# Summing the four tiles of a modulation part in one PSUM bank, in a two-layer hybrid trunk on one Trainium2 core

## The chip, the core and the metric

The kernel runs on one core of one Trainium2 chip. Its engines are TensorE (PE, with its weight loads shown apart as PEld), VectorE (DVE), ScalarE (ACT), GpSimd (POOL) and SyncE (SP), which issues the weight transfers. The metric is the device time of one execution in microseconds (us), the median of several runs. Everything is 32-bit.

## What is computed

Two layers of a diffusion trunk are applied to 128 prompt tokens and 128 latent tokens, which share all weights (D = 2048). What matters here is the modulation: each layer turns two conditioning vectors (one for the prompt, one for the latent) into six vectors of 2048, and these scale, shift and gate the activations.

```
mod = silu(c) @ w_ada[l] + b_ada[l]                  # (2, 6 * 2048), w_ada[l] is 2048 x 12288, 100 MB
sh_a, sc_a, g_a, sh_f, sc_f, g_f = split(mod, 6)     # the six parts
h = rmsnorm(x, ng[0]) * (1 + sc_a) + sh_a
attention, gated convolution, RWKV-7 mixing of h; output projection
x = x + g_a * rmsnorm(o, ng[1])
h = rmsnorm(x, ng[2]) * (1 + sc_f) + sh_f
x = x + g_f * rmsnorm(swiglu(h), ng[3])
```

Parts 0 and 1 (`sh_a`, `sc_a`) are needed at the start of a layer, parts 2 to 5 only after its RWKV mixing.

## The kernel before

**Weights.** SP streams all weights through eight slots `rawW` of 512 KB, one chunk each. A chunk's load waits until the chunk eight places before it is used (`chunk_used`, which PE counts up), so the order of PE's work sets when transfers start. For the large products ACT rounds a chunk to `hiW`, DVE makes the rest `loW`, and PE takes three products per block. The chunks of `w_ada` go to PE as they are.

**Modulation.** A part of 2048 columns is made in four tiles of 512 columns. A tile is 8 chunks, 16 blocks k of 128 rows. `ada_chunks` (L864) multiplies each block by `csR`, in which the two columns of block k stand at `2*k`; 32 columns from there are the stationary operand, so the two wanted sums come out in the first two of 32 rows and the other 30 are not used. Block k goes to rows `32*(k%4)` of the bank, so four strips hold partial sums. When a tile is done, three steps follow, here called **eviction**, **turn** and **scatter**: DVE copies the bank (128x512) to `rows`; PE multiplies `rows` by the constant `C_SELT` (`turn_rows` L874, four products of 128x2), which adds the strips and puts columns on partitions; DVE copies 8 numbers per partition into `modT`. PE waits for the eviction (`rr_v` in the mixing, `rows_out` elsewhere), DVE for the turn (`rp_T`, `ada_post`).

**Where the tiles are made.** Parts 0 and 1 of layer 0 are made ahead of everything, in a loop (`ada`, L880). Parts 0 and 1 of layer 1 are made in layer 0's channel mixer: PE's `block_with_ada` (L1222) has one tile in each of the blocks j = 1 to 8, and its turn in the block after. Parts 2 to 5 of a layer are made during its RWKV mixing, one part in each of the four passes f = 0 to 3 (PE L1035, DVE L1576), 8 passes in all. A pass handles two of eight heads and is a long chain over all engines, and the modulation chunks stand in PE's order where PE would wait:

- **Head:** DVE mixes and forms `rkv`, `kk`, `ksq` (L1581 to L1594); PE makes the low-rank products (`xwa,wS`, L1045, which wait for ACT's `gS` L578), ACT the sigmoids (L583), DVE the running sums (L1602) and scaled operands. Tile 0 of the part (8 chunks, bank 7) is multiplied at the very start of the pass; DVE's L1596 evicts it between `ksq` and the running sums. Six chunks of tile 1 follow.
- **Masks:** PE L1076, DVE L1647, the last two chunks of tile 1.
- **Levels:** `levels` (PE L1093, DVE L1667) runs for v = 0, 1, 2 and in each for w = 0, 1. A step is PE `X,tmp` (waits for POOL's `tmp`, L826, and DVE's `X`), ACT's copy to `U` (named `ga`), PE `ga,X` and `X,ga`, DVE's update of `X` (L1677, in the first step L1673). After each step PE has one or two chunks of tile 2. The turns of tiles 0 and 1 stand ahead of those chunks in w = 0 of v = 0 and v = 1 (L1118).
- **States:** L1140 to L1184; the turn of tile 2 stands ahead of the product `be,AE` (L1153), and the chunks of tile 3 in between.
- **Tail:** mean and variance, gating, and the turn of tile 3 (L1190) ahead of the next pass.

Of the kernel before, what the change touches and what calls it, by code (L numbers as in the profile page):

```python
# [17 lines left out]
F32 = mybir.dt.float32  # L18
# [54 lines left out]
C_SELT = C_SIN + P  # L73
C_ONE = C_SELT + 2
C_HALF = C_ONE + P
# [13 lines left out]
def constants():  # L89
    c = np.zeros((P, C_ALL), np.float32)  # L90
    i = np.arange(P)
    same = lambda b: (i[:, None] // b == i[None, :] // b).astype(np.float32)
    c[:, C_ID:C_ID + P] = np.eye(P)
    c[:, C_BO:C_BO + P] = same(RH)
    c[:, C_BM:C_BM + P] = same(RH) / RH
    for n in range(LEVELS):
        both = same(1 << n) - same(2 << n)
        c[:, C_LV + n * HALF:C_LV + (n + 1) * HALF] = np.concatenate([both[:HALF, :HALF]] * 2)
    c[:, C_I2:C_I2 + HALF] = np.concatenate([np.eye(HALF)] * 2)
    s, t = i[:, None], i[None, :]  # L100
    for d, (excl, incl) in enumerate([(s < t, s <= t), (s > t, s >= t)]):
        c[:, C_TRI + d * 256:C_TRI + d * 256 + P] = excl
        c[:, C_TRI + d * 256 + P:C_TRI + (d + 1) * 256] = incl
    half = HD // 2
    inv = (np.float32(1.0) / (np.float32(10000.0) ** (np.arange(0, half, 2, dtype=np.float32) / np.float32(half))))
    ar = (i // 64).astype(np.float32)[:, None] * inv
    ac = (i % 64).astype(np.float32)[:, None] * inv
    ang = np.concatenate([ar, ar, ac, ac], axis=-1).astype(np.float32)
    sign = np.repeat(np.array([-1, 1, -1, 1], np.float32), 32)
    c[:, C_COS:C_COS + P] = np.cos(ang)  # L110
    c[:, C_SIN:C_SIN + P] = np.sin(ang) * sign
    for row in range(P):
        if row % 32 < 2:
            c[row, C_SELT + row % 32] = 1
    c[:, C_ONE:C_ONE + P] = 1
    c[:, C_HALF] = -0.5
    return c


def hybrid_trunk(nc, A, O):  # L120
    ctx = ExitStack()
    with ctx:
# [25 lines left out]
        s0bd = sb("s0bd", [P, 2, P])  # L148
        csR = sb("csR", [P, 64])
        mixF = sb("mixF", [P, 12, 256])  # L150
# [26 lines left out]
        with ExitStack() as ph:  # L177
            uT = sb("uT", [P, 14, 2, 130], F32, ph)
            with ExitStack() as ph2:
# [22 lines left out]
                X = sb("X", [P, 2, 4, P], F32, ph2)  # L202
                rows3 = sb("rows3", [P, 2, NW], F32, ph2)
                Vt = sb("Vt", [P, 2, P], F32, ph2)
# [73 lines left out]

        AB_BANK = (((4, 5), (6, 0)), ((1, 2), (3, 4)))

# [118 lines left out]
        def _(act):  # L399
# [300 lines left out]
            act.wait_ge(cs_done, 4)  # L700
            csv = csR[:, 0:2 * KT].rearrange("p (k c) -> p c k", c=2)
            act.activation(csv, bank[0][:, 0:2 * KT].rearrange("p (g k) -> p g k", g=2), ACT.Copy).then_inc(cs_done, 1)
# [134 lines left out]
        def _(pe):  # L837
# [25 lines left out]

            def ada_chunks(q, c0, c1, b, k0=None):  # L864

                for c in range(c0, c1):
                    pe.wait_ge(raw_full[c % SLOTS], q * 8 + 16 * (c // SLOTS + 1))
                    for n in range(2):
                        k = 2 * c + n if k0 is None else k0 + 2 * (c - c0) + n
                        strip = 32 * (k % 4)  # L870
                        e = mm(bank[b][strip:strip + 32, :], csR[:, 2 * k:2 * k + 32], rawW[:, c % SLOTS, n], k < 4, k >= KT - 4)
                    e.then_inc(chunk_used, 1)

            def turn_rows(rows, b):  # L874

                for j in range(4):
                    e = mm(bank[b][:, 2 * j:2 * j + 2], rows[:, j * P:(j + 1) * P], con[:, C_SELT:C_SELT + 2])
                return e

# [152 lines left out]
            def rwkv(l):  # L1032
                pe.wait_ge(u_v, l * 3 + 3)
                settle(pe)
                for f in range(FT):  # L1035
# [3 lines left out]

                    ada_chunks(qa, 0, 8, 7)  # L1040
                    pe.wait_ge(lr_act, l + 1)
# [15 lines left out]

                    pe.wait_ge(rr_v, it * 4 + 1)
                    ada_chunks(qa + 2, 0, 6, 7)
                    pe.wait_ge(rw_sig, it + 1)  # L1060

                    for d in range(2):
# [15 lines left out]
                        e.then_inc(rw_A, 1)  # L1078
                    ada_chunks(qa + 2, 6, 8, 7)

# [12 lines left out]
                    def levels(n, m, v, first=False):  # L1093


                        for w in range(2):
# [10 lines left out]
                            for d in range(2):  # L1107
# [9 lines left out]
                                e.then_inc(lv_XM, 1)  # L1117
                            if w == 0 and v < 2:  # L1118
                                pe.wait_ge(rr_v, it * 4 + v + 1)
                                turn_rows(rows3[:, v], 5).then_inc(rp_T, 1)  # L1120
                            if w == 1 and first:

                                pe.wait_ge(rw_bg, it + 1)
                                pe.wait_ge(rr_v, it * 4 + 2)
                                for d in range(2):
# [6 lines left out]
                            c0 = (0, 1, 2, 3, 4, 6, 8)[2 * v + w]  # L1132
                            ada_chunks(qa + 4, c0, (0, 1, 2, 3, 4, 6, 8)[2 * v + w + 1], 4)

# [5 lines left out]
                    for half, (ready, done) in enumerate(((rw_Rs, rw_S1), (rw_R2, rw_SA))):  # L1140
# [8 lines left out]
                        e.then_inc(done, 1)  # L1149
                        ada_chunks(qa + 6, 4 * half, 4 * half + 2, 3)  # L1150
                        if half == 0:
                            pe.wait_ge(rr_v, it * 4 + 3)
                            turn_rows(rows3[:, 0], 5).then_inc(rp_T, 1)  # L1153
                            pe.wait_ge(rw_S1s, it + 1)
# [8 lines left out]
                            e.then_inc(rw_W2, 1)  # L1163
                            ada_chunks(qa + 6, 2, 4, 3)

# [17 lines left out]
                    e.then_inc(rw_ST, 1)  # L1183
                    ada_chunks(qa + 6, 6, 8, 3)  # L1184
                    pe.wait_ge(rw_y, it + 1)
                    mm(bank[2][:, 0:256], blkm, yy[0]).then_inc(rw_mean, 1)
                    pe.wait_ge(rw_y2, it + 1)
                    mm(bank[2][:, 256:512], blkm, yy[1]).then_inc(rw_var, 1)
                    pe.wait_ge(rr_v, it * 4 + 4)
                    turn_rows(rows3[:, 1], 5).then_inc(rp_T, 1)  # L1190

            def ffn(l):
# [29 lines left out]
                def block_with_ada(j):  # L1222

                    for i in range(FFN_CHUNKS):
# [111 lines left out]
        def _(dve):  # L1336
# [18 lines left out]

            mod = modT[:].rearrange("p m k g -> p (m k g)")

            def ada(q, i, a):
# [199 lines left out]
            def rwkv(l):  # L1558
# [17 lines left out]
                for f in range(FT):  # L1576
# [90 lines left out]
                    def levels(n, m, v, first=False):  # L1667
                        for w in range(2):
# [19 lines left out]
                            if w == 0 and v < 2:  # L1688
# [24 lines left out]
                    tile_done(qa + 6)  # L1713
                    dve.tensor_copy(rows3[:, 1], bank[3][:]).then_inc(rr_v, 1)
                    if f == FT - 1:
# [12 lines left out]
                       ALU.subtract).then_inc(rw_lo, 1)  # L1728
                    dve.wait_ge(rp_T, it * 4 + 4)
                    R.mark(dve.tensor_copy(mod[:, bass.ds(f * 32 + 88, 8)], bank[5][:, 0:8]))  # L1730
                    R.sync()

            def ffn(l):
# [41 lines left out]
                def block_with_ada(j):  # L1775
# [17 lines left out]
                    for n in range(4):  # L1793
# [4 lines left out]
                        else:  # L1798
                            low(j, 20 + 2 * n, 22 + 2 * n)
                        if n == 0 and ada_in(l, j - 1):  # L1800
                            dve.wait_ge(ada_post, 8 + (j - 1))
                            S.mark(dve.tensor_copy(mod[:, (j - 2) * 8:(j - 1) * 8], bank[7][:, 0:8]))
                        dve.wait_ge(chunk_used, place(l, j, 2 * CPT + 2 * n + 1) + 1 + SLOTS)
                        add_down(n, first=j == 1)
                    if ada_in(l, j):
                        dve.wait_ge(chunk_used, place(l, j, FFN_CHUNKS - 1) + 3 + SLOTS)
# [144 lines left out]
```

## Time and profile before

| | |
|---|---|
| median of 3 runs | 2952.3 us (2951.86 to 2954.18) |
| the profiled execution's own time | 2961.25 us |
| its span, first to last instruction | 2959.5 us |
| PE busy | 2797.1 us, 95% of the span |
| PEld, DVE, ACT, POOL busy | 73%, 54%, 37%, 4% |
| mean granted TensorE clock | 0.968 of full |
| HBM read | 595.28 MB, 202 GB/s over the span |

The span is a sequence of stages with different limits. In the large products PE is always busy and whatever PE does not do shortens the span. In the mixing passes (356 to 651 us and 1803 to 2101 us) PE, DVE, ACT and POOL wait for each other in turn, and an instruction counts only if it stands in the chain at that place. The granted clock is 1.00 or 0.50: the two levels of TensorE's clock, 2.4 and 1.2 GHz.

### The profile page before, as it was taken

The page shows a single profiled execution, that of the slowest core. Times are in us where ns is not written, and L with a number is a line of the kernel's source. Part 1 is how long each engine was busy: PE and PEld are TensorE (multiplying, and loading weights), DVE is VectorE, ACT ScalarE, POOL GpSimd, SP SyncE. Part 2 cuts the span into 40 slices and gives each one's busy share as a digit, 9 for nine tenths or more (in the row PEclk, how much of TensorE's full clock was granted, in tenths as well). Part 3 has the DMA queues.
Part 4 walks back from the last instruction along what each step waited for, and adds up shares of the span by engine and source line. Part 5 has one row for each costly group of instructions (what it writes and reads, how often), then busy time and mean ns, then how long its engine had stood idle before and what let it go on. Part 6 is the DMA issues. An engine that isn't in the chain of part 4 may idle for free. (4 is left out here: it accounts for less than half of the span.)

```text
span 2959.5 us, 43417 instructions
## 1 busy us (share of the span) xinstructions
PE 2797.1 (95%) x17443; PEld 2168.0 (73%) x17443; DVE 1603.2 (54%) x2132; ACT 1105.2 (37%) x1493; POOL 130.8 (4%) x201
## 2 busy tenths in 40 slices
PE   6899988899899999999989998888989999999998
PEld 1588755568777777777878886555778888888887
DVE  0466555545655555555565755555455555555556
ACT  0344422224433333333444442222344444444443
POOL 0000011110000000000000002111000000000000
PEclk9999988899999999999999998998999999999999
DMA  9765676656477777777655555666636666666663
GB/s 363 269 188 147 205 242 225 228 187 192 123 235 234 234 233 241 242 237 225 187 160 149 162 155 202 230 230 229 205 123 191 191 189 192 191 192 191 190 188 128
DMA packets 317567, 601.11 MB, mean 203 GB/s; under 512 B 23216, under 2 KB 29320, under 8 KB 317128
## 3 DMA queue, kind: packets, MB, share of 16 engines
q1 hardware_dynamic: 310064, 594.99, 63.3%
q10 hardware_dynamic: 7320, 3.51, 0.5%
q8 instruction: 136, 2.23, 0.3%
q14 instruction: 47, 0.39, 0.0%
HBM read 595.28 MB, written 3.15 MB: 202 GB/s over the span
## 5 line engine op out<-in xcount | busy, mean ns | idle before, releaser
L1773 DVE TENSOR_TENSOR loW<-rawW,hiW 128x1024 fp32r<-128x1024 f32 x484 | 593.1, 1225 | 614.4 <-ACT hiW L669 614.1
L839 PE MATMUL bank<-hiW,actH 128*128 128x512 f32 (+1 forms) x2304 | 900.5, 391 | 4.3 <-DVE loW L1449 2.2
L839 PE MATMUL bank<-hiW,actL 128*128 128x512 f32 (+1 forms) x2304 | 890.9, 387 | 0.0
L839 PE MATMUL bank<-loW,actH 128*128 128x512 f32 (+1 forms) x2304 | 890.6, 387 | 0.0
L669 ACT ACTIVATE hiW<-rawW 128x1024 fp32r<-128x1024 f32 x484 | 513.0, 1060 | 829.8 <-PE bank L839 797.0
L839 PEld LDWEIGHTS bank<-hiW,actH 128*128 128x128 f32 x2304 | 433.5, 188 | 113.5 <-issue 21.1
L839 PEld LDWEIGHTS bank<-hiW,actL 128*128 128x128 f32 x2304 | 433.4, 188 | 88.7
L839 PEld LDWEIGHTS bank<-loW,actH 128*128 128x128 f32 x2304 | 433.8, 188 | 86.2 <-issue 1.0
L839 PE MATMUL bank<-rawW,csR 128*32 128x512 f32 x1536 | 271.6, 646 | 27.8 <-DMA rawW<-in_w_ada 27.2
L1449 DVE TENSOR_TENSOR loW<-rawW,hiW 128x1024 fp32r<-128x1024 f32 (+1 forms) x160 | 182.1, 1149 | 128.1 <-ACT hiW L508 127.7
L839 PE MATMUL bank<-hiW,ffH 128*128 128x512 f32 x640 | 251.1, 392 | 0.0
L508 ACT ACTIVATE hiW<-rawW 128x1024 fp32r<-128x1024 f32 (+1 forms) x160 | 157.5, 1003 | 249.2 <-PE bank L839 157.3
L839 PE MATMUL bank<-hiW,ffL 128*128 128x512 f32 x640 | 249.2, 389 | 0.0
L839 PE MATMUL bank<-loW,ffH 128*128 128x512 f32 x640 | 249.0, 389 | 0.0
L1346 DVE TENSOR_TENSOR loW<-rawW,hiW 128x1024 fp32r<-128x1024 f32 x108 | 131.3, 1224 | 119.1 <-ACT hiW L405 118.2
L405 ACT ACTIVATE hiW<-rawW 128x1024 fp32r<-128x1024 f32 x108 | 113.3, 1059 | 127.5 <-PE bank L839 127.5
L839 PEld LDWEIGHTS bank<-rawW,csR 128*32 128x32 f32 x1536 | 43.7, 114 | 145.9 <-DMA rawW<-in_w_ada 95.5
L839 PEld LDWEIGHTS bank<-hiW,ffH 128*128 128x128 f32 x640 | 120.1, 188 | 31.1 <-issue 5.0
L839 PEld LDWEIGHTS bank<-hiW,ffL 128*128 128x128 f32 x640 | 120.1, 188 | 25.3
L839 PEld LDWEIGHTS bank<-loW,ffH 128*128 128x128 f32 x640 | 120.2, 188 | 24.5
L1677 DVE TENSOR_TENSOR X<-X,bank 128x512 f32<-128x512 f32 x80 | 55.0, 687 | 130.2 <-PE bank L839 130.2
L1760 DVE TENSOR_TENSOR o<-o,bank 128x512 f32<-128x512 f32 x160 | 102.1, 679 | 7.4 <-PE bank L839 7.4
(272 smaller groups left out, 2359.9 us busy)
## 6 DMA issues: line engine op xcount, KB each, us to landing
rawW<-in_w_ada SPq DMA_DIRECT2D x384, 512.0 KB, 6.2
rawW<-in_w_gate SPq DMA_DIRECT2D x176, 512.0 KB, 3.7
rawW<-in_w_up SPq DMA_DIRECT2D x176, 512.0 KB, 3.7
rawW<-in_w_down SPq DMA_DIRECT2D x176, 512.0 KB, 3.7
rawW<-in_w_in SPq DMA_DIRECT2D x144, 512.0 KB, 3.6
rawW<-in_w_out SPq DMA_DIRECT2D x64, 512.0 KB, 3.7
rawW<-in_w_in SPq DMA_DIRECT2D x16, 160.0 KB, 2.3
x<-in_x_prompt SPq DMA_DIRECT2D x1, 1024.0 KB, 7.2
```

The lines of the kernel that those rows point to most:

```text
L405: act.activation(hiW[:, c % LEAD, :, 0:width], rawW[:, c % SLOTS, :, 0:width], ACT.Copy).then_inc(hi_ready, 1)
L508: act.activation(hiW[:, i % LEAD, :, 0:width], rawW[:, i % SLOTS, :, 0:width], ACT.Copy).then_inc(hi_ready, 1)
L669: act.activation(hiW[:, i % LEAD], rawW[:, at % SLOTS], ACT.Copy).then_inc(hi_ready, 1)
L839: return pe.matmul(out, a, b, start=start, stop=stop, skip_group_check=True)
L1346: TT(loW[:, slot, :, 0:width], rawW[:, slot, :, 0:width], hiW[:, c % LEAD, :, 0:width].bitcast(F32), ALU.subtract).then_inc(lo_ready, 1)
L1449: TT(loW[:, slot, :, 0:width], rawW[:, slot, :, 0:width], hiW[:, i % LEAD, :, 0:width].bitcast(F32), ALU.subtract).then_inc(lo_ready, 1)
L1677: TT(X[:, d], X[:, d], bank[2 + d][:].rearrange("p (s t) -> p s t", s=4), ALU.add).then_inc(lv_X, 1)
L1760: e = dve.tensor_copy(out, made) if first else TT(out, out, made, ALU.add)
L1773: TT(loW[:, slot], rawW[:, slot], hiW[:, i % LEAD].bitcast(F32), ALU.subtract).then_inc(lo_ready, 1)
```

## The change

The four tiles of a part are summed in one bank. `csR` now holds each block's two columns between six zeros on either side, 14 columns per block; a tile a takes 32 columns from `14*k + 6 - 2*a`, so its sums come out in rows `2a` and `2a+1` of the strip, and of the first eight rows the others receive zeros. Only the first four products of tile 0 start the bank. After tile 3 there is one eviction, one turn (`turn_part`, 128x8 instead of 128x2) and one scatter (`part_in`, 128x32 with a reordering). In the mixing all four tiles use bank 5, so a mask product moves from bank 5 to bank 7 (`AB_BANK`) and the turn goes to bank 4. The loop ahead of layer 0 keeps a turn per tile.

```diff
-C_ONE = C_SELT + 2
+C_ONE = C_SELT + 8
...
-        csR = sb("csR", [P, 64])
+        csR = sb("csR", [P, KT * 14 + 32])
...
-        AB_BANK = (((4, 5), (6, 0)), ((1, 2), (3, 4)))
+        AB_BANK = (((4, 7), (6, 0)), ((1, 2), (3, 4)))
...
-            def ada_chunks(q, c0, c1, b, k0=None):
+            def ada_chunks(q, c0, c1, b, k0=None, a=0):
...
-                        e = mm(bank[b][strip:strip + 32, :], csR[:, 2 * k:2 * k + 32], rawW[:, c % SLOTS, n], k < 4, k >= KT - 4)
+                        w = 14 * k + 6 - 2 * a
+                        e = mm(bank[b][strip:strip + 32, :], csR[:, w:w + 32], rawW[:, c % SLOTS, n], k < 4 and a == 0, k >= KT - 4)
...
+            def turn_part(rows, b):
+
+                for j in range(4):
+                    e = mm(bank[b][:, 8 * j:8 * j + 8], rows[:, j * P:(j + 1) * P], con[:, C_SELT:C_SELT + 8])
                 return e
...
-                    ada_chunks(qa, 0, 8, 7)
+                    ada_chunks(qa, 0, 8, 5, a=0)
...
-                    pe.wait_ge(rr_v, it * 4 + 1)
-                    ada_chunks(qa + 2, 0, 6, 7)
+                    ada_chunks(qa + 2, 0, 6, 5, a=1)
...
-                            if w == 0 and v < 2:
-                                pe.wait_ge(rr_v, it * 4 + v + 1)
-                                turn_rows(rows3[:, v], 5).then_inc(rp_T, 1)
...
                         if half == 0:
-                            pe.wait_ge(rr_v, it * 4 + 3)
-                            turn_rows(rows3[:, 0], 5).then_inc(rp_T, 1)
...
-                    pe.wait_ge(rr_v, it * 4 + 4)
-                    turn_rows(rows3[:, 1], 5).then_inc(rp_T, 1)
+                    pe.wait_ge(rr_v, it + 1)
+                    turn_part(rows3, 4).then_inc(rp_T, 1)
...
                             if i == 5:
-                                pe.wait_ge(rows_out, 2 + 8 + (j - 1))
-                            ada_chunks(0, at + 1, at + 3, 6, 4 * (i // 6))
-                        if i == 2 * CPT - 1 and ada_in(l, j - 1):
-                            turn_rows(rows1[:, 0], 7).then_inc(ada_post, 1)
+                                pe.wait_ge(rows_out, 2 + 8 + (j - 1) // 4)
+                            ada_chunks(0, at + 1, at + 3, 6, 4 * (i // 6), a=(j - 1) % 4)
+                        if i == 2 * CPT - 1 and ada_in(l, j - 1) and j % 4 == 1:
+                            pe.wait_ge(rows_out, 2 + 8 + j // 4)
+                            turn_part(rows1[:, 0], 7).then_inc(ada_post, 1)
...
+            def part_in(part, b):
+
+                return dve.tensor_copy(modT[:, part].rearrange("p (a j) g -> p j a g", a=4),
+                                       bank[b][:, 0:32].rearrange("p (j a g) -> p j a g", j=4, a=4))
...
-                    tile_done(qa)
-                    dve.tensor_copy(rows3[:, 0], bank[7][:]).then_inc(rr_v, 1)
...
-                                tile_done(qa + 2)
-                                dve.tensor_copy(rows3[:, 1], bank[7][:]).then_inc(rr_v, 1)
...
-                                dve.wait_ge(rp_T, it * 4 + v + 1)
-                                R.mark(dve.tensor_copy(mod[:, bass.ds(f * 32 + v * 8 + 64, 8)], bank[5][:, 0:8]))
...
-                    tile_done(qa + 4)
-                    dve.tensor_copy(rows3[:, 0], bank[4][:]).then_inc(rr_v, 1)
...
-                    dve.wait_ge(rp_T, it * 4 + 3)
-                    R.mark(dve.tensor_copy(mod[:, bass.ds(f * 32 + 80, 8)], bank[5][:, 0:8]))
...
-                    dve.tensor_copy(rows3[:, 1], bank[3][:]).then_inc(rr_v, 1)
+                    dve.tensor_copy(rows3[:], bank[5][:]).then_inc(rr_v, 1)
...
-                    dve.wait_ge(rp_T, it * 4 + 4)
-                    R.mark(dve.tensor_copy(mod[:, bass.ds(f * 32 + 88, 8)], bank[5][:, 0:8]))
+                    dve.wait_ge(rp_T, it + 1)
+                    R.mark(part_in(f + 2, 4))
```

On PE, between the first and the second step of the levels (v = 0), before: `X,tmp` is a step's first product, `con,rows` the turn, `rawW,csR` a chunk.

```order
L839 MATMUL bank<-X,tmp 64x64 [waits lv_C,lv_X]
L839 MATMUL bank<-X,tmp 64x64 x7
L839 MATMUL bank<-con,rows 128x2 [waits rr_v]
L839 MATMUL bank<-con,rows 128x2 x3
L839 MATMUL bank<-rawW,csR 32x512 [waits raw_full0]
L839 MATMUL bank<-rawW,csR 32x512
L839 MATMUL bank<-X,tmp 64x64 [waits lv_C,lv_X]
```

The same place with the change:

```order
L839 MATMUL bank<-X,tmp 64x64 [waits lv_C,lv_X]
L839 MATMUL bank<-X,tmp 64x64 x7
L839 MATMUL bank<-rawW,csR 32x512 [waits raw_full0]
L839 MATMUL bank<-rawW,csR 32x512
L839 MATMUL bank<-X,tmp 64x64 [waits lv_C,lv_X]
```

The turn and its wait for the eviction are gone; the chunk and the second step's `X,tmp` follow directly. The place in v = 1 changes in the same way.

On PE in the states, before: `sigaa,X` and `be,AE` are two products of the chain.

```order
L839 MATMUL bank<-sigaa,X 64x64 x7
L839 MATMUL bank<-rawW,csR 32x512 [waits raw_full0]
L839 MATMUL bank<-rawW,csR 32x512
L839 MATMUL bank<-rawW,csR 32x512 [waits raw_full1]
L839 MATMUL bank<-rawW,csR 32x512
L839 MATMUL bank<-con,rows 128x2 [waits rr_v]
L839 MATMUL bank<-con,rows 128x2 x3
L839 MATMUL bank<-be,AE 64x64 [waits rw_S1s,rw_bv]
```

With the change:

```order
L839 MATMUL bank<-sigaa,X 64x64 x7
L839 MATMUL bank<-rawW,csR 32x512 [waits raw_full0]
L839 MATMUL bank<-rawW,csR 32x512
L839 MATMUL bank<-rawW,csR 32x512 [waits raw_full1]
L839 MATMUL bank<-rawW,csR 32x512
L839 MATMUL bank<-be,AE 64x64 [waits rw_S1s,rw_bv]
```

Here too the turn of tile 2 is gone, and `be,AE` follows the two chunks of tile 3.

On DVE in the head of a pass, before (`ksq` is the last step of the mix, `cs` the running sums):

```order
L1594 TENSOR_TENSOR ksq<-kk 128x256 [waits fsteps]
L1596 COPY rows<-bank 128x512 [waits chunk_used]
L1598 MEMSET cs 128x4
L1602 SCALAR_TENSOR_TENSOR cs<-con,sigaa 128x128 [waits rw_sig]
L1602 SCALAR_TENSOR_TENSOR cs<-con,sigaa 128x128 x3
```

With the change (its lines are numbered otherwise):

```order
L1600 TENSOR_TENSOR ksq<-kk 128x256 [waits fsteps]
L1602 MEMSET cs 128x4
L1606 SCALAR_TENSOR_TENSOR cs<-con,sigaa 128x128 [waits rw_sig]
L1606 SCALAR_TENSOR_TENSOR cs<-con,sigaa 128x128 x3
```

The eviction between `ksq` and the running sums is gone, and with it DVE's wait for the chunks of tile 0.

## Rows read from the trace of the kernel before

**Rows 1.** Busy by stretch: us, then each engine's busy us, clock, DMA share, GB/s.
```profile
356.00:651.00 295.00, 257.04 (x3387) 171.74 (x3386) 156.73 (x345) 79.30 (x169) 51.88 (x86) 0.88 0.67 229
770.00:1440.00 670.00, 670.00 (x3107) 526.50 (x3106) 358.08 (x368) 260.18 (x266) 0.00 (x0) 1.00 0.73 230
```
**Rows 2.** All instructions on the tile rows: PE's turns (ns min/median/max).
```profile
L839 PE MATMUL bank<-con,rows x384: 164/251/372, 39.4 to 2095.3; 128*128 128x2 f32 x192
```
**Rows 3.** Timeline, channel mixer of layer 0, a turn and what follows it.
```profile
924.24 0.95 PE L839 MATMUL bank<-con,rows 128*128 128x2 f32 x8
...
925.04 0.49 PE L839 MATMUL bank<-hiW,ffH 128*128 128x512 f32 x1
```
**Rows 4.** Timeline, layer 0, f = 1, levels, v = 0: start us, us, engine, line.
```profile
455.70 1.58 POOL L826 TENSOR_TENSOR tmp<-AC,con 128x256 f32<-128x256 f32 x2 [1.94 <-PE bank L839]
...
456.30 1.86 PE L839 MATMUL bank<-con,rows 128*128 128x2 f32 x8
456.41 0.42 DVE L1673 TENSOR_TENSOR X<-X,bank 128x256 f32<-128x256 f32 x1 [0.43 <-PE bank L839]
...
458.09 1.92 PE L839 MATMUL bank<-rawW,csR 128*32 128x512 f32 x4
...
459.94 1.98 PE L839 MATMUL bank<-X,tmp 64*64 64x64 f32 x32
```
**Rows 5.** Busy by stretch: levels of f = 0, a dip, levels of f = 1.
```profile
382.60:394.20 11.60, 11.43 (x248) 8.98 (x247) 6.37 (x14) 2.73 (x6) 5.03 (x8) 1.00 0.34 106
451.70:461.90 10.20, 10.20 (x94) 8.29 (x95) 2.97 (x9) 0.98 (x2) 3.98 (x6) 0.50 0.23 79
454.30:469.00 14.70, 14.59 (x247) 11.36 (x246) 6.23 (x14) 2.73 (x6) 4.31 (x6) 0.74 0.23 70
```
**Rows 6.** Timeline, layer 0, f = 1, levels, v = 1.
```profile
469.11 1.05 PE L839 MATMUL bank<-con,rows 128*128 128x2 f32 x8
470.09 1.05 PE L839 MATMUL bank<-rawW,csR 128*32 128x512 f32 x4
```
**Rows 7.** Timeline, layer 0, f = 1, states.
```profile
484.64 0.77 ACT L628 ACTIVATE be<-bank 64x256 f32<-64x256 f32 x2 [3.43 <-PE bank L839]
...
485.52 1.05 PE L839 MATMUL bank<-con,rows 128*128 128x2 f32 x8
486.50 0.68 PE L839 MATMUL bank<-be,AE 64*64 64x64 f32 x16
```
**Rows 8.** Timeline, layer 0, from f = 1 to the head of f = 2.
```profile
502.43 1.05 PE L839 MATMUL bank<-rawW,csR 128*32 128x512 f32 x4 [0.24 <-DMA rawW<-in_w_ada]
...
502.66 0.29 ACT L578 ACTIVATE gS<-wg 96x128 f32<-96x128 f32 x1
...
503.41 1.13 PE L839 MATMUL bank<-xwa,wS 32*128 32x256 f32 x8
...
506.55 0.84 ACT L583 ACTIVATE sigaa<-bank,col 128x256 f32<-128x256 f32 x2
...
507.18 0.68 DVE L1596 COPY rows<-bank 128x512 f32<-128x512 f32 x1
...
507.79 0.41 DVE L1602 TENSOR_TENSOR_SCAN cs<-con,sigaa 128x128 f32<-128x128 f32 x1
```
**Rows 9.** DMA queue, 486 to 521 us: packets, MB, share of 16 engines.
```profile
q1 hardware_dynamic: 6331, 12.22, 98.3%
```
**Rows 10.** Timeline, layer 0, from f = 2 to the head of f = 3.
```profile
577.02 1.13 PE L839 MATMUL bank<-xwa,wS 32*128 32x256 f32 x8 [0.50 <-issue]
...
580.16 0.84 ACT L583 ACTIVATE sigaa<-bank,col 128x256 f32<-128x256 f32 x2
...
581.76 0.41 DVE L1602 TENSOR_TENSOR_SCAN cs<-con,sigaa 128x128 f32<-128x128 f32 x1
```
**Rows 11.** All instructions on modT: scatter, and the nearest 128x32 operation.
```profile
L1383 DVE TENSOR_TENSOR modT<-modT,col x8: 181/191/193, 108.1 to 2104.5; 128x32 f32<-128x32 f32 x8
...
L1730 DVE COPY modT<-bank x8: 157/158/159, 428.6 to 2101.0; 128x8 f32<-128x8 f32 x8
```

More of the change, by code:

```diff
@@ L112, in constants @@
     for row in range(P):
-        if row % 32 < 2:
+        if row % 32 < 8:
             c[row, C_SELT + row % 32] = 1
@@ L202, in hybrid_trunk @@
                 X = sb("X", [P, 2, 4, P], F32, ph2)
-                rows3 = sb("rows3", [P, 2, NW], F32, ph2)
+                rows3 = sb("rows3", [P, NW], F32, ph2)
                 Vt = sb("Vt", [P, 2, P], F32, ph2)
@@ L700, in _ @@
             act.wait_ge(cs_done, 4)
-            csv = csR[:, 0:2 * KT].rearrange("p (k c) -> p c k", c=2)
+            csv = csR[:, 0:14 * KT].rearrange("p (k c) -> p c k", c=14)[:, 6:8]
             act.activation(csv, bank[0][:, 0:2 * KT].rearrange("p (g k) -> p g k", g=2), ACT.Copy).then_inc(cs_done, 1)
@@ L877, in turn_rows @@
                     e = mm(bank[b][:, 2 * j:2 * j + 2], rows[:, j * P:(j + 1) * P], con[:, C_SELT:C_SELT + 2])
+                return e
+            def turn_part(rows, b):
+                for j in range(4):
+                    e = mm(bank[b][:, 8 * j:8 * j + 8], rows[:, j * P:(j + 1) * P], con[:, C_SELT:C_SELT + 8])
                 return e
@@ L1078, in rwkv @@
                         e.then_inc(rw_A, 1)
-                    ada_chunks(qa + 2, 6, 8, 7)
+                    ada_chunks(qa + 2, 6, 8, 5, a=1)
                     pe.wait_ge(rw_m, it * 2 + 2)
@@ L1132, in levels @@
                             c0 = (0, 1, 2, 3, 4, 6, 8)[2 * v + w]
-                            ada_chunks(qa + 4, c0, (0, 1, 2, 3, 4, 6, 8)[2 * v + w + 1], 4)
+                            ada_chunks(qa + 4, c0, (0, 1, 2, 3, 4, 6, 8)[2 * v + w + 1], 5, a=2)
                     for v in range(LEVELS // 2):
@@ L1149, in rwkv @@
                         e.then_inc(done, 1)
-                        ada_chunks(qa + 6, 4 * half, 4 * half + 2, 3)
+                        ada_chunks(qa + 6, 4 * half, 4 * half + 2, 5, a=3)
                         if half == 0:
-                            pe.wait_ge(rr_v, it * 4 + 3)
-                            turn_rows(rows3[:, 0], 5).then_inc(rp_T, 1)
                             pe.wait_ge(rw_S1s, it + 1)
@@ L1163, in rwkv @@
                             e.then_inc(rw_W2, 1)
-                            ada_chunks(qa + 6, 2, 4, 3)
+                            ada_chunks(qa + 6, 2, 4, 5, a=3)
                     pe.wait_ge(rw_SAs, it + 1)
@@ L1183, in rwkv @@
                     e.then_inc(rw_ST, 1)
-                    ada_chunks(qa + 6, 6, 8, 3)
+                    ada_chunks(qa + 6, 6, 8, 5, a=3)
                     pe.wait_ge(rw_y, it + 1)
@@ L1687, in levels @@
                                 TT(flat(nrm[:]), bank[6][:, 0:256], flat(v_), ALU.mult).then_inc(rw_bv, 1)
-                            if w == 0 and v < 2:
-                                dve.wait_ge(rp_T, it * 4 + v + 1)
-                                R.mark(dve.tensor_copy(mod[:, bass.ds(f * 32 + v * 8 + 64, 8)], bank[5][:, 0:8]))
                     for v in range(LEVELS // 2):
                         levels(it * (2 * LEVELS) + v * 4, it * (2 * LEVELS - 2) + v * 4, v, first=v == 0)
-                    tile_done(qa + 4)
-                    dve.tensor_copy(rows3[:, 0], bank[4][:]).then_inc(rr_v, 1)
                     dve.wait_ge(rw_W2, it + 1)
@@ L1799, in block_with_ada @@
                             low(j, 20 + 2 * n, 22 + 2 * n)
-                        if n == 0 and ada_in(l, j - 1):
-                            dve.wait_ge(ada_post, 8 + (j - 1))
-                            S.mark(dve.tensor_copy(mod[:, (j - 2) * 8:(j - 1) * 8], bank[7][:, 0:8]))
+                        if n == 0 and ada_in(l, j - 1) and j % 4 == 1:
+                            dve.wait_ge(ada_post, 8 + j // 4)
+                            S.mark(part_in(j // 4 - 1, 7))
                         dve.wait_ge(chunk_used, place(l, j, 2 * CPT + 2 * n + 1) + 1 + SLOTS)
                         add_down(n, first=j == 1)
-                    if ada_in(l, j):
+                    if ada_in(l, j) and j % 4 == 0:
                         dve.wait_ge(chunk_used, place(l, j, FFN_CHUNKS - 1) + 3 + SLOTS)
```

1 line of the change is left out of this document (removed).

## The prediction

> **What bounds the kernel now.** I read the busy times by stretch first, to see which stage has which limit. In the channel mixer of layer 0 PE is busy for all of 670 us at clock 1.00: there whatever PE no longer does shortens the span. In the mixing passes PE is busy for 257 of 295 us and no engine or DMA is full, so the limit is a chain through all engines [rows 1]. Next came the instructions on the tile `rows`: a turn is 8 records of PE (4 products of two records each), and 384 records are 48 turns; 8 lie ahead of layer 0, 8 in the channel mixer, 32 in the mixing [rows 2]. Last I read the timeline around each turn and eviction, asking only one thing: when was what follows it on that engine otherwise ready?
>
> **The change part by part.** Of the 40 turns that are not ahead of layer 0, 10 remain: 2 in the channel mixer and 8 in the mixing, each at the end of a part. What goes is:
>
> *Channel mixer, 6 turns.* A turn starts at 924.24 and the next product at 925.04, with PE busy before and behind it [rows 3]: 0.80 us, all on the path since PE is full there. 6 x 0.80 = **4.8 us**. The evictions there are DVE work beside a full PE (DVE 358 of 670 us) and count for nothing; if DVE were late, PE would show idle time, and it shows none [rows 1].
>
> *Levels, v = 0, 8 turns.* The second `X,tmp` needs DVE's `X`, ready at 456.83, and POOL's `tmp`, ready at 457.28; it starts at 459.94, behind the turn (from 456.30 to 458.09) and a chunk [rows 4]. Without the turn the chunk goes from 456.30 to 458.15, later than both, so the turn's whole 1.79 us are on the path. But this place runs at half clock: the granted clock is 0.50 from 451.7 to 461.9 [rows 5]. If that dip keeps its time, 1.79 us of later work, which ran at full clock, moves into it and takes twice its time, and only half, 0.9 us, is won. If the dip is tied to the work, all 1.79 is won. A turn at full clock takes 0.98 [rows 6]; 7 of the 8 passes have the dip here, f = 0 of layer 0 does not (clock 1.00 [rows 5]). I take 1.0 each, near the lower end, because nothing shows that the dip would end earlier: 8 x 1.0 = **8.0 us**, between 7.2 and 13.5.
>
> The Trainium skill ("TensorE: Matmul & The Clock Gate", section LDWEIGHTS) gives a weight load a time by its columns alone, 107 ns for 128 columns. By that rule the 8 loads of a turn are an estimated 0.85 us at either clock, and this term would be 6.8 us and the predicted time 2926.2. The records of the turns run from 164 to 372 ns [rows 2], longer by more than a factor of two, so the rows decide.
>
> *Levels, v = 1, 8 turns.* From 469.11 to 470.09, ahead of a chunk that is followed by the next `X,tmp`, at full clock [rows 6]: 8 x 0.98 = **7.8 us**.
>
> *States, 8 turns.* `be,AE` needs ACT's `be`, ready at 485.41; the turn holds PE from 485.52 to 486.50 [rows 7]. That is 0.98 us of the chain in every pass, but not of every pass's end. From 486 to 521 us the DMA queue is 98.3% busy [rows 9], 12.22 MB in 35 us, 1.5 us for a chunk. It catches up with slots that the states set free in a bunch, and the last chunk of the next pass's tile 0 comes at 502.43, so PE starts `xwa,wS` at 503.41 although ACT's `gS` was there at 502.95 [rows 8]. A saturated queue does not deliver earlier because slots come free 1 us earlier. So this gain counts in full only in f = 3, behind which there is no tile 0: 2 x 0.98 = **2.0 us**.
>
> *Junctions between passes, 6.* Here the states' gain and the head's eviction come together. In the first, PE has no slack; the sigmoids end at 507.39, and the running sums start at 507.79, behind the eviction from 507.18 [rows 8]. Without eviction they start behind the sigmoids: 0.40 us won. In the next, PE was idle for 0.50 us ahead of `xwa,wS`, so that product can come 0.50 earlier, and from the sigmoids' end at 581.00 to the sums at 581.76 are another 0.76 [rows 10]: 1.26 us won. I take their mean, 0.83: 6 x 0.83 = **5.0 us**, between 2.4 (all like the first) and 9.5 (0.98 of the turn and 0.6 of the eviction, if transfers hold nothing back).
>
> *What is added.* The wider scatter stands between a pass's last DVE step and the next pass's first. It was 0.16 us for 128x8; an addition of 128x32 takes 0.19 [rows 11]: 8 x 0.03, **0.3 us** lost. The turn with 8 columns for 2 is dominated by its weight loads and gets no price. The chunk products keep form and count. The other evictions (v = 0, states, tail) and scatters stand on DVE ahead of waits for PE and hide there. New waits: `turn_part` waits for its eviction exactly where the last turn did; behind it are the next tile 0 and, in f = 3, the output projection, as before.
>
> **The sum** is 4.8 + 8.0 + 7.8 + 2.0 + 5.0 - 0.3 = 27.3 us. The profiled execution took 2961.25 us and would take 2933.9. The median of the runs shown is 9 us below it, 0.3%, too little to scale a term, so the same 27.3 us give **2925.0 us**. With the terms' ends the gain is 24 to 38 us, 2914 to 2928.
>
> **The rivals.** *(1) The clock stays low longer.* Turns kept PE busy in the dip, where PE is busy for 10.20 of 10.20 us [rows 5]; with less of such work the clock may rise later. The levels took 11.60 us at clock 1.00 and 14.70 at 0.74, which is 7.6 us at half clock: 3.1 us lost, 0.41 per us of half clock [rows 5]. If the dip lasted to the states, from 461.9 to 484.6, that would be 22.7 x 0.41 = 9.3 us in each of 8 passes, 74 in all: about 2999 us, slower than before. It decides from 27.3 / 8 / 0.41 = 8.3 us more of half clock per pass. Against it: what moves up in the turn's place is PE work too, and f = 0 goes through the same levels at 1.00. The Trainium skill says in the same page (section What's actually happening) that activity is what releases the throttle, which is this rival's rule; the dips behind the thin stretches of PE agree with it, and no run here shows a level without its turn.
>
> *(2) The dips vanish.* The removal shifts all work against the clock's switching. If 7 passes ran like f = 0, each would win 3.1 less the 0.81 us by which its turn was slowed, 2.3 us more: 16 us, about 2909. The one pass without a dip speaks for it, seven against it.
>
> *(3) Another wait takes the turn's place in the levels.* If POOL's `tmp` or DVE's `X` were later than shown, the 15.8 us of both levels would go: about 2941. Against it: at v = 0 there is 0.87 us between POOL's end and the new start of `X,tmp` [rows 4].
>
> *(4) The passes are paced by the transfers*, so that less work on PE and DVE does nothing in them. Then 4.8 + 2.0 us remain, 2945.5 us. For it: the queue is full from 486 to 521 [rows 9]; against it: over the whole mixing the DMA share is 0.67 [rows 1].
>
> **How the numbers follow.** A measurement of this kernel tells about 0.2%, 5.9 us, from no change. Chances: forecast 0.72, rival 1 0.07 (0.05 slower, 0.02 cancelling the gain), rival 2 0.08, rival 3 0.07, rival 4 0.06 (half of it within 0.2%). Faster: 0.72 + 0.08 + 0.07 + 0.03 = 0.90; same 0.05; slower 0.05. The range reaches from rival 2, less 1 us, to rival 3: 2908 to 2941; rivals 1 and 4 lie outside.
>
> **What would show it.** 18 turns instead of 48 (144 records). In the levels `rawW,csR` follows `X,tmp` directly; v = 0 to v = 1 of f = 1 shortens from 14.7 us by 1 to 1.8, with the same 0.26 of clock lost. `xwa,wS` starts right behind the last chunk in all junctions, with PE waiting for DMA ahead of it by about 1 us more than now, and the running sums start directly behind the sigmoids. The channel mixer's blocks without a turn are 0.80 us shorter. I am wrong if the mixing's mean clock falls below 0.85, if `X,tmp` waits for POOL, or if a pass does not shorten by at least 2 us.

## The result and the profile after

The changed kernel takes 2931.2 us, the median of 4 runs (2928.4 to 2933.8), against 2953.2 us for the kernel before (4 runs): a ratio of 0.992, 95% interval 0.991 to 0.994. Forecast were 2925.0 us, between 2908 and 2941. The direction and the range held; 22 us were won where 27.3 were forecast.

Busy time by stretch in the changed kernel, answering to [rows 1] and [rows 5]: the mixing of layer 0, 670 us of its channel mixer, then the half clock in the levels of f = 1 and those levels up to v = 1 (us, then PE, PEld, DVE, ACT and POOL busy, clock, DMA share, GB/s):

```profile
356.00:651.00 295.00, 253.75 (x3346) 166.68 (x3347) 157.89 (x338) 86.31 (x175) 51.73 (x86) 0.91 0.69 236
757.00:1427.00 670.00, 670.00 (x3061) 521.60 (x3060) 354.71 (x357) 260.17 (x266) 0.00 (x0) 1.00 0.70 230
448.30:455.20 6.90, 6.83 (x54) 6.10 (x56) 1.00 (x4) 0.60 (x1) 3.96 (x6) 0.53 0.39 142
452.60:464.40 11.80, 11.63 (x239) 8.79 (x238) 5.57 (x12) 2.73 (x6) 4.27 (x6) 0.88 0.30 91
```

The channel mixer is as full of PE as before. The mixing's clock rose from 0.88 to 0.91. The levels of f = 1 up to v = 1 took 14.70 us at clock 0.74 [rows 5] and now take 11.80 at 0.88.

All instructions on `rows`, answering to [rows 2]: 144 records of PE, the 18 turns that were forecast.

```profile
L839 PE MATMUL bank<-con,rows x144: 172/256/362, 39.3 to 2060.1; 128*128 128x8 f32 x80, 128*128 128x2 f32 x64
```

The same levels in the timeline, answering to [rows 4] and [rows 6]:

```profile
452.62 1.97 PE L839 MATMUL bank<-X,tmp 64*64 64x64 f32 x32
...
453.93 1.58 POOL L826 TENSOR_TENSOR tmp<-AC,con 128x256 f32<-128x256 f32 x2 [2.53 <-PE bank L839]
454.52 1.50 PE L839 MATMUL bank<-rawW,csR 128*32 128x512 f32 x4
454.64 0.42 DVE L1677 TENSOR_TENSOR X<-X,bank 128x256 f32<-128x256 f32 x1 [0.43 <-PE bank L839]
...
455.95 1.15 PE L839 MATMUL bank<-X,tmp 64*64 64x64 f32 x32
...
464.49 1.05 PE L839 MATMUL bank<-rawW,csR 128*32 128x512 f32 x4
465.47 1.15 PE L839 MATMUL bank<-X,tmp 64*64 64x64 f32 x32
```

The chunk products follow `X,tmp` directly, and the next `X,tmp`, at 455.95, waits for neither DVE (done at 455.06) nor POOL (done at 455.51). From the first `X,tmp` to the place of v = 1's turn it was 469.11 - 454.39 = 14.72 us (the first `X,tmp` of before started 1.91 us ahead of the turn of [rows 4]) and is now 464.49 - 452.62 = 11.87: 2.85 us less, of which the turn held 1.79. Forecast were 1 to 1.8 us.

The junction into f = 2, answering to [rows 8]:

```profile
496.69 1.05 PE L839 MATMUL bank<-rawW,csR 128*32 128x512 f32 x4 [0.29 <-DMA rawW<-in_w_ada]
...
497.68 1.13 PE L839 MATMUL bank<-xwa,wS 32*128 32x256 f32 x8
...
500.81 0.84 ACT L583 ACTIVATE sigaa<-bank,col 128x256 f32<-128x256 f32 x2
...
501.68 1.37 DVE L1606 TENSOR_TENSOR_SCAN cs<-con,sigaa 128x128 f32<-128x128 f32 x4 [0.95 <-ACT sigaa L583]
```

As forecast, `xwa,wS` starts right behind the last chunk, PE waits for DMA ahead of that chunk, and the sums start right behind the sigmoids. But this wait did not grow by 1 us: it is 0.29 us, before 0.24 [rows 8]. Over all six junctions the sums started 0.35 to 0.77 us behind the sigmoids before, and start 0.03 us behind them now, once 0.2; from `xwa,wS` to the sums that is 3.1 us less in all.

To see where the time went, the transposes of `ff` serve as milestones: each layer has 88, the first at the start and the last at the end of its channel mixer. Before (ns min/median/max, then first and last start):

```profile
L1199 PE MATMUL bank<-con,ff x88: 270/272/273, 829.3 to 1502.6; 128*128 128x128 f32 x88
L1199 PE MATMUL bank<-con,ff x88: 270/272/273, 2279.1 to 2906.4; 128*128 128x128 f32 x88
```

After:

```profile
L1199 PE MATMUL bank<-con,ff x88: 270/272/273, 816.2 to 1489.6; 128*128 128x128 f32 x88
L1199 PE MATMUL bank<-con,ff x88: 270/272/273, 2241.4 to 2874.7; 128*128 128x128 f32 x88
```

| Stretch (us, from these rows and the spans 2959.5 and 2928.8) | before | after | won |
|---|---|---|---|
| start to channel mixer of layer 0 (holds its mixing) | 829.3 | 816.2 | 13.1 |
| channel mixer of layer 0 | 673.3 | 673.4 | -0.1 |
| to channel mixer of layer 1 (holds its mixing) | 776.5 | 751.8 | 24.7 |
| channel mixer of layer 1 | 627.3 | 633.3 | -6.0 |
| to the end | 53.1 | 54.1 | -1.0 |

The profiled execution of before (2961.25 us) lay 8.0 us above the median of 2953.2, that of the changed kernel 0.5 below its own, so this table's 30.7 us are 8.6 more than the medians' 22.1. Two things are not as forecast. The mixing won 37.8 us, more than the 22.5 us of its terms. And the channel mixers, forecast to win 4.8 us in layer 0 and nothing in layer 1, whose code is not touched, won nothing and lost 6.0.

The products of the channel mixers show the loss at once. All matmuls by shape, before (busy us, mean ns):

```profile
L839 PE MATMUL bank<-loW,actH 128*128 128x512 f32 x2240 | 873.0, 390 | 0.0
...
L839 PE MATMUL bank<-hiW,ffH 128*128 128x512 f32 x640 | 251.1, 392 | 0.0
L839 PE MATMUL bank<-hiW,ffL 128*128 128x512 f32 x640 | 249.2, 389 | 0.0
L839 PE MATMUL bank<-loW,ffH 128*128 128x512 f32 x640 | 249.0, 389 | 0.0
```

And after:

```profile
L839 PE MATMUL bank<-loW,actH 128*128 128x512 f32 x2240 | 872.9, 390 | 0.0
...
L839 PE MATMUL bank<-hiW,ffH 128*128 128x512 f32 x640 | 254.2, 397 | 0.0
L839 PE MATMUL bank<-hiW,ffL 128*128 128x512 f32 x640 | 253.1, 396 | 0.0
L839 PE MATMUL bank<-loW,ffH 128*128 128x512 f32 x640 | 253.0, 395 | 0.0
```

The 1,920 products on `ffH` and `ffL` cost 11.0 us more (760.3 against 749.3), those on `actH` nothing. The 192 on `lastH` and `lastL` behind them went from 389 to 396 ns too.

### The profile page after: what moved, and what is told of

The parts are those of the page before. It is cut to its first block and busy times, and to the rows that moved or that the text cites. A ratio compares the mean times of both kernels' runs of the same rounds, so it can differ in the third digit from the quotient of the medians.

```text
span 2928.8 us, 42861 instructions
## 1 busy us (share of the span) xinstructions
PE 2766.5 (94%) x17203; PEld 2122.1 (72%) x17203; DVE 1583.4 (54%) x2072; ACT 1105.2 (38%) x1493; POOL 130.8 (4%) x201
```

## Experiments

Each kernel was timed beside the kernel before on the same chip; times against the changed kernel's 2931.2 us are across chips, on which the medians of the kernel before go from 2953.1 to 2958.5 us. The half clock "in the levels" is the stretch at clock 0.5 that reaches into the first pair of levels of a pass, as in [rows 5].

### Why the products on ffH and ffL became slower

`con` grew by 6 columns, `csR` by 192 and `rows3` shrank, so the tiles allocated behind them moved. That suggested their place in SBUF, the memory that holds them.

**a1 and a4: the kernel before with 32 bytes ahead of `col`, or ahead of `tmp3` only.**

```diff
+        pad = sb("pad", [P, 8])
         col = sb("col", [P, COLS])
```

> The kernel before with an unused tile of 8 floats (32 bytes a partition) allocated ahead of col, so that every later tile lies 32 bytes higher; nothing else. Before, ffH and ffL begin on a multiple of 64 bytes and their products take 389 ns; after, they begin 32 bytes past one and the products take 395 to 397. Theory (the place of the stationary operand in SBUF): 1,920 products x 6.5 ns = 12.5 us more, about 2966 us, products on ffH and ffL at 395 to 397 ns. Rival (the instructions of the change slow them, not the place): 2953 us within 2, products at 389 ns. In this kernel the tiles of the mixing go from 32 past a multiple of 64 onto one: if the mixing's surplus of 14 us comes from that, the time lies about 14 lower than either.

> The kernel before with 32 unused bytes ahead of tmp3 alone: only the tiles of the recurrent mixing move, from 32 bytes past a multiple of 64 onto one, as they lie in the changed kernel. Theory (the mixing's gain is the work taken out, and shorter stretches at half clock that follow from it): 2953 us within 2, seven stretches at half clock of 10.2 us as before. Rival (the surplus of 14 us in the mixing comes from the place of its tiles): about 2939 us.

a1: 2967.1 us against 2955.8, ratio 1.004 (1.002 to 1.006); the products on `ffL` at a median of 396 ns, 11.3 us lost without any other edit. a4: 2955.8, ratio 1.000 (0.998 to 1.002): the place of the mixing's tiles makes no difference that this interval could show.

**a2, a3 and b1: the changed kernel with 32 bytes ahead of `col`, 32 ahead of `sg`, and 96 ahead of `o`.**

```diff
+            pad = sb("pad", [P, 24], F32, ph)
             o = sb("o", [P, 2, D], F32, ph)
```

> The changed kernel with the same unused 32 bytes ahead of col: ffH and ffL begin on a multiple of 64 bytes again, the tiles of the mixing 32 past one, as in the kernel before. Theory (place): products on ffH and ffL at 389 ns, 12.5 us less, about 2918.5 us. Rival (instructions): 2931 us, products still at 396. If the mixing's surplus comes from the place of its own tiles, it is given back here: some 14 us more than either.

> The changed kernel with 32 unused bytes ahead of sg alone, so that only sg, ff, ffH and ffL move; the mixing's tiles stay where the change put them. Theory (place): products on ffH and ffL at 389 ns, about 2918.5 us whatever the mixing's tiles do, and the two blocks of channel mixing about 6 us shorter each. Rival (instructions): 2931 us.

> The changed kernel with 96 unused bytes ahead of o, so that o, xs, tf, lastH, lastL, sg, ff, ffH and ffL move up and the mixing's tiles stay: ffH begins at a multiple of 128 bytes (and of 1024), lastH too. So far ffH and ffL took 389 ns at a multiple of 128 and 395 to 398 at 32 and 64 past one (a1, a2, a3), and lastH 389 and 396 likewise. Theory (the place counts modulo 128): products back at 389 ns, (1,920 + 192) x 6.5 = 13.7 us less than the changed kernel, about 2917 us. Rival (another modulus, such as 256 to 1024, in which the old places all left 128): still 396, 2931 us. Rival (something else that the instructions of the change bring): 2931 us.

a2: 2935.7 (ratio 0.992, 0.989 to 0.995). a3: 2932.7 (0.992, 0.989 to 0.995). b1: 2927.4 (0.993, 0.990 to 0.996). The products stayed at 396 to 398 ns in a2 and a3 and had a median of 393 in b1. The theory in the form "a multiple of 64, or of 128, bytes" is wrong. What the fast cases had in common was that `ffH` and the weights `hiW` lay a multiple of 512 bytes apart, so the next pair separated the distance from the place.

**e2: the kernel before with 32 bytes ahead of `loW`; e1: the changed kernel with 224 bytes ahead of `o`.**

```diff
+        pad = sb("pad", [P, 8])
         with ExitStack() as over:
             loW = sb("loW", [P, SLOTS, 2, NW], F32R, over)
```

> The kernel before with 32 unused bytes ahead of loW, so that the moving operands hiW and loW and all that lies behind them, ffH and ffL too, go up by 32 bytes, while actH and actL stay. Theory (absolute place of the stationary operand): products on ffH, ffL, lastH and lastL at 395 ns as in the run with 32 bytes ahead of col, those on actH and actL at 390 as before, about 2966 us. Rival (what counts is the distance between the stationary and the moving operand): products on ffH and ffL stay at 389 and the 6,720 of 512 columns on actH and actL go to 395, some 40 us more, about 2993 us. Rival (the place of the moving operand alone): all of them slower, about 3005 us.

> The changed kernel with 224 unused bytes ahead of o: ffH, ffL, lastH and lastL lie exactly 1,024 bytes above their place in the kernel before, where their products took 389 ns, at 128 past a multiple of 1,024 as actH, actL and hiW do. A multiple of 128 alone gave only 393 (median) in the run with 96 bytes. Theory (the place counts to 256 or more bytes): 389 ns again, 2,112 products x 6.5 = 13.7 us less than the changed kernel, about 2918 us, which would beat both kernels. Rival (the old place is fast for another reason): 393 to 396 ns, 2927 to 2931 us.

e2: 2996.2 us against 2958.5, ratio 1.014 (1.011 to 1.016). All matmuls by shape, e2:

```profile
L840 PE MATMUL bank<-loW,actH 128*128 128x512 f32 x2240 | 886.4, 396 | 0.0
L840 PE MATMUL bank<-hiW,actL 128*128 128x512 f32 x2240 | 886.2, 396 | 0.0
...
L840 PE MATMUL bank<-hiW,ffL 128*128 128x512 f32 x640 | 249.3, 389 | 0.0
L840 PE MATMUL bank<-loW,ffH 128*128 128x512 f32 x640 | 249.0, 389 | 0.0
```

`ffH` and `ffL` moved along with the weights and kept 389 ns, although they lie where a1 had them at 396; `actH` and `actL` did not move and became slow. So it is the distance between the stationary operand (`act`, `ff`) and the moving one (the weights `hiW`, `loW`). e1 restores it: 2916.6 us against 2958.5, ratio 0.986 (0.984 to 0.988), the fastest kernel of the study. All matmuls by shape, e1, and its milestones:

```profile
L840 PE MATMUL bank<-hiW,ffL 128*128 128x512 f32 x640 | 249.1, 389 | 0.0
L840 PE MATMUL bank<-loW,ffH 128*128 128x512 f32 x640 | 249.0, 389 | 0.0
```

```profile
L1200 PE MATMUL bank<-con,ff x88: 270/272/273, 814.5 to 1482.1; 128*128 128x128 f32 x88
L1200 PE MATMUL bank<-con,ff x88: 270/272/273, 2236.6 to 2863.9; 128*128 128x128 f32 x88
```

The channel mixer of layer 0 takes 667.6 us, 5.7 less than before; that of layer 1 takes 627.3, as before.

| Kernel | `ffH` - `hiW`, bytes (beyond a multiple of 512) | ns, `ffH`/`ffL` | ns, `actH`/`actL` |
|---|---|---|---|
| before, a4 | 74,752 (0) | 389 | 389 |
| a1 | 74,784 (32) | 395 to 396 | 389 |
| after | 75,552 (288) | 395 to 396 | 389 |
| a2, a3 | 75,584 (320) | 396 to 398 | 389 |
| b1 | 75,648 (384) | 393 | 389 |
| e1 | 75,776 (0) | 389 | 389 |
| e2 | 74,752 (0); for `actH` 480 | 389 | 394 to 396 |

(Distances within a partition, from the allocation; times are medians. Blocks of 128 columns of `ffH` begin 512 bytes apart, so steps beyond 512 can't be told apart.)

### What carries the gain in the mixing

**d1, d2, d3: the changed kernel with one part of the old work put back, its result unused.** d1 has the eviction at the head; d2 the turn, eviction and scatter of v = 0; d3 the turn and scatter of v = 1 and the eviction behind the last level. Of PE's waits for the evictions, d1 and d3 put none back.

```diff
@@ d1, VectorE
+                    tile_done(qa)
+                    dve.tensor_copy(rowsX[:], bank[7][:])
@@ d2, TensorE, levels (d3: v == 1)
+                            if w == 0 and v == 0:
+                                turn_rows(con[:, C_TRI:C_TRI + NW], 4).then_inc(rx_T, 1)
@@ d2, VectorE, levels
+                                tile_done(qa + 2)
+                                dve.tensor_copy(rowsX[:, 0:NW], bank[7][:]).then_inc(rx_v, 1)
...
+                                dve.wait_ge(rx_T, it + 1)
+                                R.mark(dve.tensor_copy(rowsX[:, NW:NW + 8], bank[4][:, 0:8]))
```

> The changed kernel with one part put back: at the head of each pass VectorE waits for the last chunk of the pass's first tile and copies a bank of 128x512 out, as before (its result is not used). Theory (the prediction's term): 0.83 x 6 = 5 us more, about 2936 us, the stretches at half clock in the levels as in the changed kernel. Rival (this eviction also makes TensorE idle long enough to draw out the half clock): 10 to 16 us more, half clock of 10.2 us in the levels. Rival (the scans wait for ScalarE or TensorE anyway): 2931 us.

> The changed kernel with what the first pair of levels had put back: four turn products of 128x2 from constants behind the first level's products, the 128x512 eviction and the scatter of 8 columns on VectorE behind its updates (results not used). Theory (these lie in the stretch at half clock and draw it out): the half clock in the levels is back at 10.2 us and the time is 8 us of the prediction's term and up to 16 us of longer half clock above the changed kernel, 2939 to 2955 us. Rival (additive, no effect on the clock): about 2939 us with half clock of 3.4 to 6.8 us in the levels.

> The changed kernel with what the second pair of levels and the states had put back: four turn products of 128x2 at the second pair, the scatter of 8 columns on VectorE behind its updates, and one 128x512 eviction behind the last level (results not used; the turn of the states itself stays out). Theory: 7.8 us of the prediction's term more, about 2939 us, and no change to the half clock in the first pair of levels, since it lies after it. Rival (this part draws out the half clock): 16 us or more above the changed kernel with half clock of 10.2 us in the levels. Rival (the term is hidden): 2931 us.

d1: 2932.3 us, ratio 0.994 (0.992 to 0.997). d2: 2942.6, ratio 0.997 (0.996 to 0.998). d3: 2940.1, ratio 0.996 (0.995 to 0.997). Against the changed kernel's 2931.2 that is 1.1, 11.4 and 9.0 us (1.3, 11.6 and 9.2 if the gain over the kernel before is compared, chip by chip). The half clock in the levels came back to 10.2 us in five of d2's passes and stayed at 6.8 or less in d1 and d3. So v = 0 costs more than its PE time at full clock, and v = 1 and the head do not touch the clock there. In d1's timeline of this junction the eviction hides:

```profile
493.33 1.13 PE L840 MATMUL bank<-xwa,wS 32*128 32x256 f32 x8
...
496.38 0.68 DVE L1603 COPY rowsX<-bank 128x512 f32<-128x512 f32 x1
496.47 0.84 ACT L584 ACTIVATE sigaa<-bank,col 128x256 f32<-128x256 f32 x2
...
497.34 1.37 DVE L1609 TENSOR_TENSOR_SCAN cs<-con,sigaa 128x128 f32<-128x128 f32 x4 [0.27 <-ACT sigaa L584]
```

It ends 0.28 us ahead of the sums, which wait for the sigmoids. VectorE comes to the head 0.7 us earlier, relative to `xwa,wS`, than in [rows 8] (eviction 3.05 behind its start, before 3.77). In three of the six junctions it does not hide: there the sums start 0.3 to 0.5 us behind the sigmoids, together 1.1 us.

**e3 and f1: of d2's part only the eviction, or only the four turn products.**

> The changed kernel with only the 128x512 eviction of the first pair of levels put back on VectorE, and the wait of TensorE's transposes for it; no turn, no scatter (the copy is not used). All three together cost 11 us with half clock of 10.2 us in five of eight passes. Theory (each of the two engines' extra instructions lies on the chain of the levels, and the half clock follows from the whole): the eviction alone is worth 0.68 x 8 = 5.4 us, about 2936.5 us, with half clock of 6.8 us mostly. Rival (the eviction carries all of it): 2942 us, half clock 10.2 us. Rival (hidden beside TensorE's products, the turn carries it): 2931 us.

> The changed kernel with only the four turn products of 128x2 of the first pair of levels put back on TensorE, from constants; no eviction, no scatter, nothing waits for them (results not used). Turn, eviction and scatter together gave 2942.6 us, the eviction alone 2929.6. Theory (the turn stands between products that wait for it, most of it in the stretch at half clock, and draws that out): about 2939 to 2943 us, half clock of 10.2 us in most passes. Rival (the scatter, which makes VectorE wait for the turn before its next update, carries it): about 2931 us, half clock as in the changed kernel. Rival (only the combination does): in between, about 2935 us.

e3: 2929.6 us, ratio 0.990 (0.989 to 0.992): the eviction is hidden (by its gain over the kernel before, e3 is even 6.8 us faster than the changed kernel, so a comparison across chips can be off by that much). f1: 2944.7 us, ratio 0.997 (0.995 to 0.999): the turn on TensorE carries all of it, 13.5 us across chips and 12.4 by the gains over the kernel before, though nothing waits for its result. Busy time by stretch in f1, answering to the last two lines of the first fence (half clock of f = 1; first `X,tmp` to v = 1), then e3's levels:

```profile
449.10:459.20 10.10, 10.10 (x79) 8.19 (x80) 2.29 (x7) 0.60 (x1) 3.94 (x6) 0.51 0.25 95
452.70:467.20 14.50, 14.39 (x247) 11.11 (x246) 5.56 (x12) 2.73 (x6) 4.26 (x6) 0.77 0.25 71
```

```profile
450.30:462.10 11.80, 11.63 (x239) 8.81 (x238) 6.16 (x13) 2.73 (x6) 4.67 (x7) 0.88 0.32 94
```

And f1's timeline:

```profile
452.75 1.97 PE L839 MATMUL bank<-X,tmp 64*64 64x64 f32 x32
454.66 1.86 PE L839 MATMUL bank<-con 128*128 128x2 f32 x8
456.45 1.92 PE L839 MATMUL bank<-rawW,csR 128*32 128x512 f32 x4
458.31 1.68 PE L839 MATMUL bank<-X,tmp 64*64 64x64 f32 x32
```

The turn takes its old 1.79 us (454.66 to 456.45), and the half clock lasts to 459.2, 6.5 us behind the first `X,tmp`; without the turn it ended 2.6 us behind it (455.2 - 452.6). The levels are 2.7 us longer, 14.50 against 11.80, while e3's keep 11.80. It is not one pass's luck: in the levels the half clock lasts 10.2 us in four to seven of eight passes in each of the six profiles with the turn there (before, a1, a4, e2, d2, f1), and in none in the eight without it.

## Why the prediction was right, and where it was wrong

| Step | forecast, us | measured, us | by |
|---|---|---|---|
| channel mixer, 6 turns | 4.8 | 5.7 | e1, 673.3 to 667.6 |
| levels, v = 0 | 8.0 (7.2 to 13.5) | 13.5 | f1; with eviction and scatter 11.4 in d2; 22.8 between the profiles |
| levels, v = 1 | 7.8 | 9.0 | d3, with an eviction; 8.0 between the profiles |
| states, f = 3 | 2.0 | 1.9 | timeline, last `X,tmp` to `be,AE`: 6.87 us before, now 5.92 and 5.96 |
| junctions | 5.0 (2.4 to 9.5) | 3.1 | timeline, `xwa,wS` to the sums |
| scatter | -0.3 | -0.2 | 0.18 us each, before 0.16 [rows 11] |
| place of the tiles | no term | -11.8 | milestones, e1 to changed: 5.8 and 6.0; a1 lost 11.3 |

This is 5.7 + 13.5 + 9.0 + 1.9 + 3.1 - 0.2 - 11.8 = 21.2 us, against 22.1 measured. That the total came so near its forecast is in part luck: the place of the tiles, which has no term, took back 11.8 us, and the first levels won 5.5 more than theirs (by f1).

- **Channel mixer.** The step held: without the turns the stretch is 5.7 us shorter once the distance is restored. The prediction failed in what it left out: it said that the chunk products keep form and count and gave `con`, `csR` and `rows3` no price, though they lie ahead of the channel mixer's tiles. The sign that it named, blocks 0.80 us shorter, did not come: 96 products of a block lose 96 x 5.7 ns = 0.55 us (11.0 us over 1,920 products), in blocks with and without a turn and in both layers.
- **Levels, v = 0.** That the turn is on the path was right, the size was not. I took 1.0 us each, since nothing showed that the dip would end earlier. It does end earlier, and by more than the turn. The eight stretches from the first `X,tmp` to that of v = 1, summed, before, after and in f1:

```profile
sum 90.96, PE 90.89 PEld 67.39 DVE 44.51 ACT 15.69 POOL 25.09; mean PE 11.36 PEld 8.42 DVE 5.56 ACT 1.96 POOL 3.14
sum 68.13, PE 67.25 PEld 45.42 DVE 39.27 ACT 15.50 POOL 24.49; mean PE 8.41 PEld 5.68 DVE 4.91 ACT 1.94 POOL 3.06
sum 82.42, PE 82.23 PEld 60.11 DVE 39.24 ACT 15.69 POOL 24.35; mean PE 10.28 PEld 7.51 DVE 4.91 ACT 1.96 POOL 3.04
```

At clock 1.00 such a stretch takes 8.29 us with the turn and 7.48 without, so 8 x 0.81 = 6.5 of the 22.8 us are the turn itself; the other 16 are time at half clock (mean clock 0.61 to 0.68 in seven passes before, 0.76 to 0.88 in six now). That 13.5 is also the upper end of the step is luck: that end supposes 1.79 us in each of seven passes, while f1 and the changed kernel differ by 0.1 to 4.1. Rival 2, which forecast 16 us from this, was thus half right: two passes run these levels at 1.00 (before one), in the others the stretches of 10.2 us became 6.8 or 3.4. Rival 1 has the wrong sign. The Trainium skill ("TensorE: Matmul & The Clock Gate", section What's actually happening) says that activity releases the throttle; in f1 PE is busy for 10.10 of 10.10 us, with the turn in it, and the clock stays low for longer, so for these products the trace does not agree with that rule as read in rival 1.
- **Levels, v = 1.** Right: from its first `X,tmp` to that of v = 2 a pass took 9.5 us and now takes 8.5, 76.29 to 68.32 us over all eight.
- **Junctions.** From `xwa,wS` to the sums it took 4.33 to 4.75 us and now takes 4.00, once 4.2: 3.1 us over the six, inside the range. The eviction put back alone costs 1.1 by the medians, since it hides in three of them.
- **Rivals 3 and 4.** No: `X,tmp` waits for no engine, and from the first to the last sums the passes are 16 us shorter than before in layer 1 (222.0 to 205.6) and 8 in layer 0 (219.9 to 212.1), not paced by transfers.
- **Slips in the working.** The terms' upper ends add up to 37.3 us, not 38. The rows set beside the estimate for weight loads are those of products; the loads' own records (186 to 333 ns, median 192) lead to the same choice.

Of the 37.8 us that the mixing won between the profiles, the levels of v = 0 hold 22.8 and those of v = 1 8.0; the 7.0 that remain are near the 6.7 forecast for states, junctions and scatter. So the surplus lies in the first levels.

Open: f1's turn gives back 14.3 of these 22.8 us. With the same instructions as before, the levels of v = 0 take 85.1 us in a1, 89.1 in a4 and 83.5 in e2, against 90.96 in the kernel before, so a part of the other 8.5 us may be spread between profiles; no run separates it. Likewise e1 won 41.9 us on its chip (37 to 48), and the terms without the last one add up to only 33.0. Why four small products hold the clock down longer is not shown, nor whether a mere delay of 1.79 us there would do the same.

## What to carry to other kernels

A constant that grows moves all that is allocated behind it: list the distances between stationary and moving tiles before and after an edit, and pad to keep them; here 224 unused bytes were worth more than half of the change's own gain. Compare the time of untouched instructions in untouched stages first; a shift of 6 ns in 2,112 of them hid the gain of a whole stage. A small operation inside a stretch at half clock can be worth more than its time at full clock: here 14.3 us in f1's levels against 8 x 0.81, because the stretch at half clock also ended sooner without it.

## What was unexpected of the hardware

- **The distance of the two operands of a product.** 128x512 products with both operands a multiple of 512 bytes apart take 389 ns, with 32 to 480 bytes beyond one 393 to 398, for the same instructions; e2 moves the slowness from one set of tiles to the other. The weight loads' records do not change (188 ns median in both kernels). The Trainium skill ("TensorE: Matmul & The Clock Gate", section Step-by-step: what each phase is for) says that the two operands are read through ports of their own, so that loading the next weights takes nothing from the running product. By that rule the distance would not matter; the measurement differs by 4 to 9 ns a product, and decides here. What in the product takes the longer time is not shown.
- **The half clock's length.** With four products of 128x2 in the first levels of a pass it lasts 10.2 us there in five of eight passes (f1), without them 6.8 and less in all (e3 and the changed kernel), at a price of 13.5 us for work that takes 8 x 0.81 us at full clock.
